# A decoder step with experts: column-tile products in six groups an item, and constant products in the prompt steps

## The diff under test

In the experts, the column-tile products of the 32 last rows leave the unit's function and stand in groups of their own: in each gate-and-up half behind the second and the sixth unit, for four units each, and in each down half ahead of the third unit and behind the turn of the hidden rows, for all of its six or five units. A new semaphore `few_done` counts them, and they wait for the landed unit themselves. A slot is loaded anew when VectorE has split the unit (`ew_split`) and the column-tile products are done. In the prompt attention, 13 of the 16 steps of each layer get three products of constants at their end.

```diff
-                    sp.wait_ge(unit_done, n + (UD_ITEMS - (NR - 1)))
+                    sp.wait_ge(ew_split, n - (NR - 1))
+                    sp.wait_ge(few_done, n - (NR - 1))
...
                         op.then_inc(pt_ps, 1)
+                    if n < 3:
+                        idle_products(3, 7)
+                    elif n < N_STEP and (n - 3) % TT < TT - 1:
+                        idle_products(3, 6 + (n - 3) // TT % 2, 3 * P)
...
-            def rows_by_weights(before, j, x, few, outs, few_out, first, last):
+            def many_rows(before, j, x, outs, first, last):
 
                 pe.wait_ge(ew_split, item_unit(before, j) + 1)
-                w, whole = [t[:, j % NW, :] for t in (EWh, EWl)], slots[unit_slot(before, j)]
-                c = few_out.shape[-1]
+                w = [t[:, j % NW, :] for t in (EWh, EWl)]
                 for o, out in outs:
                     for n, (a, b) in enumerate(PASSES):
-                        nc.tensor.matmul(out, x[a], w[b][:, o:o + out.shape[-1]], start=first and n == 0, stop=last and n == 2)
+                        op = nc.tensor.matmul(out, x[a], w[b][:, o:o + out.shape[-1]], start=first and n == 0, stop=last and n == 2)
+                op.then_inc(unit_done, 1)
+
+            def few_rows(before, j, x, out, first, last):
+
+                w, c = unit_landed(pe, before, j), out.shape[-1]
                 for m in range(4):
-                    op = nc.tensor.matmul(few_out[32 * m:32 * m + 32], few, whole[:, m * c:m * c + c], start=first, stop=last)
-                op.then_inc(unit_done, 1)
+                    op = nc.tensor.matmul(out[32 * m:32 * m + 32], x, w[:, m * c:m * c + c], start=first, stop=last)
+                op.then_inc(few_done, 1)
 
             def gate_up(before, j0):
                 for k in range(KC):
...
+                    many_rows(before, j0 + k, [x[:, k, :] for x in (Xh, Xl)], [(c * CH, ps[:, c, 0:CH]) for c in range(4)], k == 0, k == KC - 1)
+                    if k % 4 == 1:
+                        for k2 in range(k - 1, k + 3):
+                            few_rows(before, j0 + k2, x_few[:, k2, :], ps[:, 4, 0:CH], k2 == 0, k2 == KC - 1)
...
+            def down_few(before, j0, half):
+                for m, f in enumerate(TURNED[half]):
+                    few_rows(before, j0 + m, ht_few[:, f, :], ps[:, 7, 0:256], f == 0, f == FE - 1)
...
                         if m == 2:
                             turn_hidden(i * 2, 0)
+                            down_few(before, j, 1)
                         down(before, j + m, f)
...
                     if m == 2:
                         turn_hidden(i * 2 + 1, 1)
                         gather(i + 2)
+                        down_few(before, j, 0)
                     down(before, j + m, f)
...
             for m, f in enumerate(TURNED[1]):
+                if m == 2:
+                    down_few(last_item, 0, 1)
                 down(last_item, m, f)
```

More of the change, by code:

```diff
@@ L426, in build @@
         xg_few = sem("item_few_rows_copied")
+        few_done = sem("few_rows_products")
         put_moved = sem("item_slots_moved")
@@ L1606, in gate_up @@
                 for k in range(KC):
-                    rows_by_weights(before, j0 + k, [x[:, k, :] for x in (Xh, Xl)], x_few[:, k, :],
-                                    [(c * CH, ps[:, c, 0:CH]) for c in range(4)], ps[:, 4, 0:CH], k == 0, k == KC - 1)
+                    many_rows(before, j0 + k, [x[:, k, :] for x in (Xh, Xl)], [(c * CH, ps[:, c, 0:CH]) for c in range(4)], k == 0, k == KC - 1)
+                    if k % 4 == 1:
+                        for k2 in range(k - 1, k + 3):
+                            few_rows(before, j0 + k2, x_few[:, k2, :], ps[:, 4, 0:CH], k2 == 0, k2 == KC - 1)
@@ L1610, in down @@
             def down(before, j, f):
-                rows_by_weights(before, j, [x[:, f, :] for x in (HTh, HTl)], ht_few[:, f, :],
-                                [(512 * n, ps[:, 5 + n, :]) for n in range(2)], ps[:, 7, 0:256], f == 0, f == FE - 1)
+                many_rows(before, j, [x[:, f, :] for x in (HTh, HTl)], [(512 * n, ps[:, 5 + n, :]) for n in range(2)], f == 0, f == FE - 1)
+            def down_few(before, j0, half):
+                for m, f in enumerate(TURNED[half]):
+                    few_rows(before, j0 + m, ht_few[:, f, :], ps[:, 7, 0:256], f == 0, f == FE - 1)
```

## The computation

```python
def swiglu(h, w_gate, w_up, w_down):
    return (jax.nn.silu(h @ w_gate) * (h @ w_up)) @ w_down

def moe_swiglu(h, w_router, w_gate, w_up, w_down):
    logits = (h @ w_router).astype(jnp.float32)
    top_v, top_i = lax.top_k(logits, TOP_K)
    gates = jax.nn.softmax(top_v, axis=-1)
    combine_w = jnp.sum(jax.nn.one_hot(top_i, N_EXPERTS, dtype=jnp.float32) * gates[..., None], axis=-2)
    out = jnp.zeros(h.shape, jnp.float32)
    for e in range(N_EXPERTS):
        out = out + combine_w[..., e:e + 1] * swiglu(h, w_gate[e], w_up[e], w_down[e]).astype(jnp.float32)
    return out.astype(h.dtype)
```

## The kernel as it stood

| what | value |
|---|---|
| median of three runs | 2253.28 us |
| profiled execution, its own time | 2250.49 us |
| its span in the trace | 2248.6 us |
| TensorE matmuls (PE), busy | 2071.5 us, 92% |
| TensorE weight loads (PEld), busy | 1691.0 us, 75% |
| VectorE (DVE), busy | 1017.8 us, 45% |
| ScalarE (ACT), busy | 875.3 us, 39% |
| mean DMA rate | 167 GB/s |

### One profiled run, no edit

One profiled execution on the slowest core, in us unless ns is written; L12 is line 12 of the kernel. 1 busy time (PEld: TensorE's weight loads), 2 busy tenths in 40 slices (PEclk: granted clock), 3 DMA queues, 4 the chain that ended last, 5 costly groups with the idle time before them and its releaser, 6 DMA issues. The chain is left out here.

```text
span 2248.6 us, 35768 instructions
## 1 busy us (share of the span) xinstructions
PE 2071.5 (92%) x14935; PEld 1691.0 (75%) x14935; DVE 1017.8 (45%) x1365; ACT 875.3 (39%) x1208; POOL 273.9 (12%) x330
## 2 busy tenths in 40 slices
PE   7999797789999999999998897789889999999997
PEld 5999685447899999997997785447766666666664
DVE  3244665441433223323244656430346666666664
ACT  3356243320322112213365334320335555556554
POOL 2000742000100000002001632000210111011000
PEclk9999887799999999999999897899989999999999
DMA  4542104293374466221542004472347887778773
GB/s 172 173 163 85 62 1 171 75 393 130 120 272 139 143 221 234 96 73 47 196 178 90 34 1 171 167 302 84 136 161 250 253 265 248 257 246 268 244 252 105
DMA packets 78407, 375.45 MB, mean 167 GB/s; under 512 B 10160, under 2 KB 10576, under 8 KB 69424
## 3 DMA queue, kind: packets, MB, share of 16 engines
q1 hardware_dynamic: 70992, 354.47, 44.9%
q0 software_dynamic: 7296, 19.23, 3.1%
HBM read 357.21 MB, written 84.37 MB: 196 GB/s over the span
## 5 line engine op out<-in xcount | busy, mean ns | idle before, releaser
L2087 DVE TENSOR_TENSOR expert_weights_lo<-weight_ring,expert_weights_hi 128x1408 fp32r<-128x1408 f32 (+1 forms) x141 | 207.0, 1477 | 123.5 <-ACT expert_weights_hi L1085 123.0
L1085 ACT ACTIVATE expert_weights_hi<-weight_ring 128x1408 fp32r<-128x1408 f32 (+1 forms) x144 | 181.8, 1264 | 125.4 <-PE ps L1602 124.5
L1165 PE MATMUL ps<-ffn_in_hi,weights_hi 128*128 128x288 f32 x704 | 208.7, 296 | 5.8 <-DVE weights_lo L1964 3.3
L1165 PE MATMUL ps<-ffn_in_lo,weights_hi 128*128 128x288 f32 x704 | 207.8, 295 | 0.0
L1165 PE MATMUL ps<-ffn_in_hi,weights_lo 128*128 128x288 f32 x704 | 207.1, 294 | 0.0
L1600 PE MATMUL ps<-expert_weights_hi,item_in_hi 128*128 128x352 f32 x512 | 180.4, 352 | 3.6 <-DVE item_in_lo L2113 2.0
L1165 PE MATMUL ps<-proj_in_hi,proj_weights_hi 128*128 128x288 f32 x608 | 183.6, 302 | 0.0
L1165 PE MATMUL ps<-proj_in_lo,proj_weights_hi 128*128 128x288 f32 x608 | 179.4, 295 | 0.0
L1165 PE MATMUL ps<-proj_in_hi,proj_weights_lo 128*128 128x288 f32 x608 | 178.8, 294 | 0.0
L1600 PE MATMUL ps<-expert_weights_hi,item_in_lo 128*128 128x352 f32 x512 | 166.1, 324 | 0.0
L1600 PE MATMUL ps<-expert_weights_lo,item_in_hi 128*128 128x352 f32 x512 | 165.5, 323 | 0.0
(11 more groups left out here) (342 smaller groups left out, 4339.3 us busy)
## 6 DMA issues: line engine op xcount, KB each, us to landing
weight_ring<-w_gu_moe SPq DMA_DIRECT2D x89, 704.0 KB, 4.7
ok_s<-kcache SPq DMA_DIRECT2D x16, 2032.0 KB, 8.7
ov_s<-vcache SPq DMA_DIRECT2D x16, 2032.0 KB, 8.8
weight_ring<-w_dn_moe SPq DMA_DIRECT2D x55, 512.0 KB, 4.3
residual<-w_gu_moe SPq DMA_DIRECT2D x39, 704.0 KB, 5.0
weight_ring<-w_gu SPq DMA_DIRECT2D x44, 512.0 KB, 3.6
scratch<-kcache SPq DMA_DIRECT2D x20, 1024.0 KB, 10.5
scratch<-vcache SPq DMA_DIRECT2D x20, 1024.0 KB, 12.2
```

The source lines that it names most:

```text
L1085: nc.scalar.activation(EWh[:, j % NW, 0:w], slot[:, 0:w], ACT.Copy).then_inc(ew_hi, 1)
L1165: op = nc.tensor.matmul(out, x, y, start=k == 0 and n == 0, stop=k == kn - 1 and n == 2)
L2087: v.tensor_tensor(EWl[:, j % NW, 0:w], slots[q][:, 0:w], EWh[:, j % NW, 0:w], ALU.subtract).then_inc(ew_split, 1)
```

## Measured

The edit saved 2.3% of the run time.

| | before | after |
|---|---|---|
| median of the timed runs | 2254.04 us (4 runs) | 2202.39 us (4 runs, 2197.87 to 2203.46) |
| ratio, 95% interval | | 0.9765, 0.9753 to 0.9776 |
| span of the profiled execution | 2248.6 us | 2200.3 us |
| expert stage, first to last start of a full-array product | 1638.9 to 2233.0: 594.1 us | 1638.2 to 2185.2: 547.0 us |
| float32 column-tile instructions | 1728 in 216 groups | 1728 in 48 groups |

Nearly all of it came off in the expert stage: 594.1 - 547.0 = 47.1 us of the 48.3 us between the two spans. These are rows of the source view of the split products, first of the kernel before (line 1600), then of the kernel after (line 1605); the two rows of each hold the stage's first and last start.

A forecast was written before the change was run, and what follows sets the result against it. The prediction took TensorE to bound the kernel in the expert stage. From 2253 us it subtracted 49 us for 168 switches at 0.29 us, counted zero for the constant products, and forecast 2204 us, range 2190 to 2226.

The forecast's parts named there:

- The bound: Expert stage: TensorE limits it, busy 40.00 of 40 us at full clock, against VectorE 25.84 and the DMA engines 0.86.
- The price of a switch: Expert stage: a further unit in a group adds 0.64 us, not 0.93; 168 switches at 0.29 save 49 us.
- What eats some of it: Expert stage: the turn behind two shortened down units may wait for ScalarE and VectorE; bursty loads may come late; unsized.
- The constant products: Prompt steps: they lie mostly in waits, at clock 0.70; a better clock may pay for the rest; counted as zero.
- The other side: Expert stage waits for late, bursty loads, losing all 49 us; constants on the path add 22: 2275 us; slower: 0.06.
- The sum: Whole kernel: 2253 - 49 = 2204 us, range 2190 to 2226; faster by over 0.2%: 0.90.

## Looking back

### Why the prediction was right, and which of its steps were not

The main cause is the number of switches between full-array products and 32-column tile products on a TensorE that was busy all the time in the expert stage. With the new order's semaphores, releases and constant products kept, but the column-tile products of each unit (128 rows of an expert's weights) put back to it (216 groups instead of 48), the kernel took 2247.85 us against 2202.39: 45.5 of the 51.7 us hang on the grouping. Halving the gate-and-up groups from four units to two gave back 6 us by the times, and 0.31 us for each added switch in the trace.

- **The bound.** The prediction took TensorE as the limit of the expert stage. Right: the stage went from 594.1 to 547.0 us with the same products in it.
- **The price of a switch.** It took 168 switches at 0.29 us, 49 us, from a bound: two rounds of four products within 0.32 us each. The count and the mechanism held; the size was too small. The group of four units costs 2.70 us where four single ones cost 3.72, so a switch is worth 0.34 us, and 168 of them 57 us; a further unit in a group adds 0.59 us and not the 0.64 of the bound. The narrower down groups agree: one unit cost 0.77 us in the kernel before (1805.24 to 1806.47, less two steps of 0.23), a group of six cost 2.93 us in the run that moved it behind full-array products (3.39 less two steps), and (6 x 0.77 - 2.93)/5 is 0.34.
- **What eats some of it.** It named two: the turn (the transposes of the hidden rows) behind two shortened down units would wait for them, and the loads would come late. Neither happened in the steady stage: TensorE's waits from 1690 to 2190 us hold no turn and no DMA, though loads of gate-and-up units into the ring took 6.4 us to land instead of 4.7. The wait that did come was not named: the first unit behind each down half waits for VectorE's remainder of its weights, as the down units ahead of it lost their column tiles and no longer give the time to round and subtract. It shows 15 times, 6.0 us of idle TensorE. With the group moved ahead of the last down unit it went at 14 of the 15 places, and the passage took 0.39 us instead of 1.05; 15 x 0.66 is 9.9 us. So 57 - 9.9 = 47 us remained, near the 47.1 that the stage lost.
- **The constant products.** They were counted as zero, and that term was wrong. Alone in the kernel before they took off 3.9 us (ratio 0.9985, 0.9973 to 0.9998), and on top of the groups 8 us by the medians (2210.38 without, 2202.39 with them). They lift the granted clock in the prompt attention: from 360 to 400 us it was 0.70 before, 0.66 in the changed kernel without them, and 0.87 after. Of the two levels, 1.2 and 2.4 GHz, the higher one is granted for more of the stretch, while TensorE, which still waits for ScalarE there, is busy 28.64 instead of 27.53 us. That the clock is what shortened the kernel is likely and not shown.
- **The other side.** Slower, at 2275 us, needed late loads and constants on the path; the loads did not make TensorE wait and the constants paid.
- **The sum.** 2204 us was forecast and 2202.39 measured. So small a distance is partly luck, as misses cancel: 8 us more from the switches, 10 us lost to a wait that was not seen, 4 to 8 us gained by products counted as nothing.

What stays open is which stretch gives the constants' few microseconds. From the first scores to the first sample transposes, layer 0 took 73.7 us in the kernel before (364.0 to 437.7) and 72.4 in the changed kernel without the constants (366.7 to 439.1), against 70.1 to 71.7 in the five traces with them, 70.2 in the changed kernel (365.5 to 435.7). Layer 1 took 70.4 (1366.8 to 1437.2) and 72.9 us (1367.3 to 1440.2) without, and 71.7 to 72.9 with them. That points to some 2 us in layer 0 and to nothing in layer 1, but two traces without constants are few: in six of the seven traces the expert stage opens with a full-array product, and its start alone scatters from 1638.2 to 1642.6 us. Open too is whether the groups need the early release of slots, as no run has the groups without it; the release with the groups taken apart brought little (6 us together with the constants).

### What to carry to other kernels

Where TensorE is the limit, count not only products but changes between tile shapes, and price one from the trace as the gap from the last ordinary start before to the second one behind, less the ordinary steps; what can wait for its operands should stand with its like. When small products move out of a stretch, check what they were hiding there: here they gave VectorE the time to make the next unit's remainder. And moving a group to cure such a wait can split it from a neighbour of near shape and pay the switch again, as the later down groups did (9.2 us gained, about 4 paid).

### What the runs showed of the hardware

- A pair of switches, into 32-column tiles and back, cost 0.34 us here, for 352-column and 256-column products alike; a further unit of eight instructions within a group of 352-column ones cost 0.59 us. Transposes that end in products of 32 rows lead straight into the column tiles 0.20 us cheaper than by way of full-array products (5.80 against 6.00 us).
- 78 constant products, 156 instructions, did not lengthen the kernel but shortened it by 3.9 us alone, while the granted clock rose from 0.70 to 0.87 in a stretch in which TensorE is busy about 28 of 40 us.
